# Attention stage of a two-layer inference step: unit order, value projection, scalings and first output chunks rearranged

## The chip, the cores and the metric

The kernel runs on one core of a Trainium2 chip. The metric is the device time of one execution in microseconds (us); every execution computes one whole step, loads of weights and stores of results included. The engines named below are TensorE (PE, matrix products and transposes; PEld is its weight loads), VectorE (DVE), ScalarE (ACT), GpSimd (POOL) and SyncE (SP, which issues the weight loads from memory). Each has a queue of its own and works through it in program order; engines wait for each other by semaphores.

## The reference, cut to what matters

The step runs 640 tokens (128 context tokens, 512 latent tokens) through two layers: retention and a gated ConvFFN, then windowed attention and a second ConvFFN. The change touches the attention of layer 1 only:

```
q, k, v = h @ wq, h @ wk, h @ wv           # 16 query heads, 4 key/value heads, 64 wide
context: s = q k^T * scale over the 128 context keys
latent:  block n of 128 queries sees the latent blocks n-1, n, n+1 (|distance| <= 128)
         and the 128 cached context keys; q and k are rotated (axial RoPE)
p   = softmax([s, sink])[..., :-1]          # one learned sink logit per head
out = (p v) reshaped to (tokens, 1024);  x = x + gate * (out @ wo)
```

All products are float32; projections are done as three products of a high and a low part (w_h, w_l and h_h, h_l), so one weight chunk is first cast to its high part by ACT (`hi`) and then split by POOL (`lo`).

## The kernel before, in words

**Units.** Attention is cut into 20 units (`UNITS`). A unit is one block of 128 tokens (n = 0 to 3 latent, n = 4 context) with four of the sixteen query heads. Two units with the same tokens make a pair that fills one output tile of the projection's input. A unit's keys come in blocks of 128 (`key_blocks`): latent blocks 1 and 2 have four, blocks 0 and 3 at the edges have three, the context block has one. Units run in the order n = 0, 1, 2, 3, 4, so the four context units come last.

**Steps of a unit u.** PE computes scores in two halves of two heads (`unit_scores`, L817 to L826, context L813), into the PSUM banks 0 to 3. DVE takes the row maximum of each half (`unit_max`, L1703 to L1708); ACT takes the exponentials and their sums (`unit_exp`, L1198, L1201); DVE adds the sink and takes the reciprocal (`unit_norm`, L1715, L1717); POOL multiplies all four heads by it (L1361). PE then transposes the probabilities, a key block at a time, into banks 4 to 6 (`unit_turn`, L838); DVE copies blocks 0 and 3 out of PSUM, ACT blocks 1 and 2 (`unit_pt`, L1727 and L1212); PE multiplies with the values, one key block after the other, into bank 7 (L857). The transposes of a fourth block come after the values of block 0. When a pair is done, ACT casts it to its high part (L1218) and DVE subtracts for the low part (`pair_rest`, L1734).

**Order of the queues.** It is written out by hand. PE runs in loop step u: scores of unit u+1, then the turns of unit u-1, then its values. DVE runs in its loop step u: the remainder of a finished pair (every second step), first maximum of unit u, normaliser of unit u-1, pT copy of block 0 of unit u-2, second maximum of unit u, pT copy of block 3 of unit u-2. ACT runs: cast of a finished pair, pT copies of unit u-2, both halves of exponentials of unit u. `pr` and `stat` have three buffers, `pT` has two; the scores have one set of banks, so the scores of a half of unit u+1 wait for the exponentials of that half of unit u.

**Before and after the units.** The value projection (`token_chunk`, L455) takes the two weight chunks one after the other, each over all five token tiles, one PSUM bank for each tile; ACT copies the tiles (L1182), casts two chunks of the output projection (`hi`), and issues five stores of new keys and values (L1188, L1189) before the first exponentials. The output projection (`out_proj`, L483) starts when all pairs have their remainders. It makes two halves of 512 columns; each half takes four weight chunks, each chunk five token tiles of six matmuls. Weight chunks come in a ring of four loaded (`raw`) and four split slots.

Of the kernel before, what the change touches and what calls it, by code (L numbers as in the profile page):

```python
# [23 lines left out]
P = 128  # L24
# [117 lines left out]
PT_AT = [sum(len(key_blocks(x // KVH)) for x in range(u)) for u in range(UNITS)]  # L142

PT_OF = [kb in PT_ACT for u in range(UNITS) for kb in range(len(key_blocks(u // KVH)))]
# [7 lines left out]
def build(nc, dr):  # L152
    with ExitStack() as ctx:
# [74 lines left out]
        def sT_hi(d, c0, c1):  # L228
# [53 lines left out]
        atile_done, av_evac, as_done, am_done, ae_done, ar_done, ap_done = (  # L282
            sem(n) for n in ("atile_done", "av_evac", "as_done", "am_done", "ae_done", "ar_done", "ap_done"))
# [53 lines left out]
        def out_bank(mh, t, last):  # L337

            if mh == 0:
                return (4 + t) % 8  # L340
            return (1, 2, 3, 0, 4)[t] if last else 1 + t
# [34 lines left out]
        def _(pe):  # L376
# [67 lines left out]
            def token_chunk(b, j, i, kc, ks, n_cols, bank, free):  # L444
# [3 lines left out]
                for t in range(TT):  # L448
# [10 lines left out]
                    elif last:  # L459
                        mm.then_inc(tile_done if n_cols == 512 else atile_done, 1)  # L460

            def out_proj(b, j0, i, tiles, xh, xl, ready, free, last=False, between=None):

                kcs = tiles // 2
                for mh in range(2):
# [3 lines left out]
                    for chunks in together:  # L469
# [4 lines left out]
                        for t in range(TT):  # L474
                            bank = out_bank(mh, t, last)
# [316 lines left out]
            for kc in range(2):  # L792
                def free(t):
                    if t == 4:
                        pe.wait_ge(aqk_evac, 9)
                token_chunk(b, 10 + kc, 0, kc, 4, KVH * HD, lambda t: (4 + t) % 8, free)
            pe.wait_ge(aqk_evac, 10)
            pe.wait_ge(av_evac, TT)
            pe.wait_ge(arope_done, 10)
            pe.wait_ge(at_in, 16 * AT_LOADS)  # L800
            pe.wait_ge(at_bf, 1)

            def unit_scores(u):

                n, p = u // KVH, u // 2 % 2
# [35 lines left out]

            def unit_values(u):

                kbs = key_blocks(u // KVH)
                pe.wait_ge(ap_done, u + 1)
                for kb in range(min(3, len(kbs))):
                    unit_turn(u, kb)
                if u % 2 == 0 and u >= 2:
                    pe.wait_ge(aolo_done, u // 2)
                for kb, src in enumerate(kbs):  # L850
# [4 lines left out]
                    for r in range(2):  # L855
                        kv = 2 * (u // 2 % 2) + r
# [1032 lines left out]
```

## Time and profile before

| | us |
|---|---|
| median of the runs (lowest, highest) | 2054.07 (2053.55, 2055.30) |
| the profiled execution | 2054.8 |
| its span, first to last instruction | 2053.0 |
| PE busy in the span | 1984.0 (97%) |
| DVE, ACT, POOL busy | 999.5, 663.4, 777.3 |
| value projection, units, first 60 matmuls of the output projection | 1359.7 to 1530.4 |

The profile is one execution. Times in the rows count from the span's start. A row of the timeline has start, duration, engine, source line, operation, the tiles that it writes and reads, their shape, how many instructions were merged into the row, and in brackets how long the engine sat idle before and what ended that. PEclk in a table by stretches is the TensorE clock that was granted, 1.00 for 2.4 GHz and 0.50 for 1.2 GHz.

### The profile page before, as it was taken

To read this page: it belongs to the slowest core of one execution; us is meant where nothing else is said; L and a number is where in the kernel's file an instruction comes from. 1 tells how busy PE (TensorE), PEld (TensorE's weight loads), DVE (VectorE), ACT (ScalarE), POOL (GpSimd) and SP (SyncE) were. 2 spreads that over 40 slices of the span, in tenths; PEclk is the share of its full clock that TensorE was granted. 3 is DMA by queue.
4 is the path that set the end of the run, shared out by engine and by line. 5 is a ranking of instruction groups with operands and counts; after the bars stand their busy time and mean duration, and the time that the engine had idled before them with its cause. 6 is when DMAs were issued, how large, how long until landed. Compare 5 with 4: busy or idle time off the path is not lost.

```text
span 2053.0 us, 29532 instructions
## 1 busy us (share of the span) xinstructions
PE 1984.0 (97%) x11280; PEld 1695.6 (83%) x11280; DVE 999.5 (49%) x1333; ACT 663.4 (32%) x1323; POOL 777.3 (38%) x535
## 2 busy tenths in 40 slices
PE   6999999999999999999999999988989999999998
PEld 4787887888698768998998998885558998998996
DVE  3423430432343047662564476656625673675475
ACT  5332223213222315331332234325525331332232
POOL 4342333234333325333223334438835333333332
PEclk9999999999999999999999999999989999999999
DMA  8421332232133203432432222520003322222221
GB/s 341 164 72 62 124 113 92 93 113 72 62 125 112 77 36 114 154 113 72 154 130 94 74 72 82 172 78 1 1 21 115 122 82 82 73 72 82 72 72 52
DMA packets 53558, 195.75 MB, mean 95 GB/s; under 512 B 5968, under 2 KB 7376, under 8 KB 52432
## 3 DMA queue, kind: packets, MB, share of 16 engines
q1 hardware_dynamic: 48096, 174.68, 25.2%
q10 hardware_dynamic: 5360, 19.65, 2.5%
q8 instruction: 71, 1.16, 0.2%
q14 instruction: 31, 0.25, 0.0%
HBM read 187.23 MB, written 7.08 MB: 95 GB/s over the span
## 4 chain that ended last, share of the span: by engine, by line
PE 85%; DVE 4%; issue 3%; POOL 3%; ACT 2%; DMA 1%; DVEq 1%; SPq 1%; ACTq 1%; POOLq 0%
PE ps L440 35%; PE ps L483 21%; PE ps L455 17%; PE ps L653 2%; PE ps L683 2%; PE ps L502 2%; PE ps L393 1%; DVE front L1386 1%; ACT pr L1198 1%; POOL pr L1361 1%; DMA first_w<-first_dram 1%; POOL h_l L1285 1%; PE ps L397 1%; PE ps L838 1%; PE ps L530 1%
## 5 line engine op out<-in xcount | busy, mean ns | idle before, releaser
L1242 POOL TENSOR_TENSOR w_l<-raw,w_h 128x1024 fp32r<-128x1024 f32 x232 | 567.6, 2449 | 1057.4 <-ACT w_h L887 1057.4
L440 PE MATMUL ps<-h_h,w_h 128*128 128x384 f32 (+1 forms) x1696 | 529.3, 312 | 0.0
L440 PE MATMUL ps<-h_h,w_l 128*128 128x384 f32 (+1 forms) x1696 | 523.1, 308 | 0.0
L440 PE MATMUL ps<-h_l,w_h 128*128 128x384 f32 (+1 forms) x1696 | 523.0, 308 | 0.0
L887 ACT CAST w_h<-raw 128x1024 fp32r<-128x1024 f32 x232 | 245.3, 1059 | 554.6 <-PE ps L483 290.6
L440 PEld LDWEIGHTS ps<-h_h,w_h 128*128 128x128 f32 x1696 | 321.2, 189 | 12.6 <-issue 10.8
L440 PEld LDWEIGHTS ps<-h_l,w_h 128*128 128x128 f32 x1696 | 321.4, 189 | 2.5 <-issue 2.4
L440 PEld LDWEIGHTS ps<-h_h,w_l 128*128 128x128 f32 x1696 | 321.1, 189 | 0.0
L1643 DVE SCALAR_TENSOR_TENSOR cc<-ca,vec,cc 128x641 f32<-128x641 f32 x88 | 223.4, 2538 | 14.3 <-issue 13.1
L455 PE MATMUL ps<-w_h,h_h 128*128 128x512 f32 (+1 forms) x520 | 199.8, 384 | 1.0 <-issue 1.0
L455 PE MATMUL ps<-w_l,h_h 128*128 128x512 f32 (+1 forms) x520 | 198.2, 381 | 0.0
L455 PE MATMUL ps<-w_h,h_l 128*128 128x512 f32 (+1 forms) x520 | 198.2, 381 | 0.0
L1431 DVE TENSOR_TENSOR ps<-ps,gate 128x512 f32<-128x512 f32 x110 | 76.2, 692 | 240.8 <-PE ps L483 240.7
L483 PE MATMUL ps<-w_h,m_h 128*128 128x512 f32 x440 | 171.3, 389 | 0.0
L483 PE MATMUL ps<-w_h,m_l 128*128 128x512 f32 x440 | 171.3, 389 | 0.0
L483 PE MATMUL ps<-w_l,m_h 128*128 128x512 f32 x440 | 171.3, 389 | 0.0
L1600 DVE SCALAR_TENSOR_TENSOR front<-ps,small,front 128x512 f32<-128x512 f32 x20 | 14.9, 747 | 211.0 <-POOL small L1261 211.0
L455 PEld LDWEIGHTS ps<-w_h,h_h 128*128 128x128 f32 x520 | 97.8, 188 | 23.3 <-issue 4.9
L455 PEld LDWEIGHTS ps<-w_h,h_l 128*128 128x128 f32 x520 | 97.8, 188 | 18.9
L455 PEld LDWEIGHTS ps<-w_l,h_h 128*128 128x128 f32 x520 | 97.8, 188 | 18.6 <-issue 0.2
L1361 POOL TENSOR_SCALAR pr<-pr,stat 128x384 f32<-128x384 f32 (+2 forms) x80 | 98.0, 1243 | 33.5 <-DVE stat L1717 33.5
L1641 DVE TENSOR_SCALAR cc<-ca,vec 128x641 f32<-128x641 f32 x88 | 60.5, 688 | 85.9 <-ACT ca L1125 83.9
(202 smaller groups left out, 2809.6 us busy)
## 6 DMA issues: line engine op xcount, KB each, us to landing
raw<-stream_dram SPq DMA_DIRECT2D x312, 512.0 KB, 3.5
first_w<-first_dram SPq DMA_DIRECT2D x16, 512.0 KB, 15.7
gate<-gate_b_dram ACTq DMA_DIRECT2D x4, 1024.0 KB, 4.8
S<-state_dram ACTq DMA_DIRECT2D x4, 1024.0 KB, 7.2
new_state_dram<-st_out ACTq DMA_DIRECT2D x8, 512.0 KB, 3.8
xt<-x_dram ACTq DMA_DIRECT2D x5, 512.0 KB, 9.9
y_dram<-front SPq DMA_DIRECT2D x5, 512.0 KB, 2.6
rope_t<-rope_t_dram ACTq DMA_DIRECT2D x4, 512.0 KB, 3.6
```

Source lines behind the costliest of these rows:

```text
L440: mm = nc.tensor.matmul(ps[:, banks + half, 0:width(half)], w, x[:, k, lo_hi(half)], start=(k == 0 and n == 0), stop=(k == KT - 1 and n == 2))
L455: mm = nc.tensor.matmul(ps[:, bank(t), 0:n_cols], x[:, k, t * P:(t + 1) * P], w, start=(k == 0 and n == 0), stop=(k == KT - 1 and n == 2))
L483: mm = nc.tensor.matmul(ps[:, bank, :], x[:, k, t * P:(t + 1) * P], w, start=(k == 0 and n == 0), stop=(k == tiles - 1 and n == 2))
L502: mm = nc.tensor.matmul(ps[32 * g:32 * g + 32, 4 + par, :], csil[:, k, :], raw[:, s, kk * 512:(kk + 1) * 512], start=(k < 4), stop=(k >= 4))
L653: mm = nc.tensor.matmul(out, x, w[:, c, :], start=(n == 0), stop=(stop and n == 2))
L683: mm = nc.tensor.matmul(ps[:, 6 + d, :], q[:, t, c * P:(c + 1) * P], S[:, d, t, :], start=False, stop=(t == 1))
L887: nc.scalar.copy(w_h[:, r, :], raw[:, s, :]).then_inc(hi_ready[r], 1)
L1242: nc.gpsimd.tensor_tensor(w_l[:, r, :], raw[:, s, :], w_h[:, r, :].bitcast(F32), ALU.subtract).then_inc(raw_used[s], 1)
L1361: op = nc.gpsimd.tensor_scalar(p, p, stat[:, u % 3, 5, g:g + 1], None, ALU.mult)
L1431: V.tensor_tensor(out, out, gate[:, int(t == 0), cols], ALU.mult)
L1641: V.tensor_scalar(c, a[:, 1:1 + CONV], tap[1], tap[3], ALU.mult, ALU.add)
L1643: V.scalar_tensor_tensor(out=c, in0=a[:, 0:CONV], scalar=tap[0], in1=c, op0=ALU.mult, op1=ALU.add)
```

## The change

- The units get an order of their own (`PAIRS`): pairs of block 0, then one context pair, block 1, the second context pair, block 2, block 3.
- PE: the value projection goes token tile by token tile through both weight chunks, two tiles to a bank (banks 4 to 6), and the scores of unit 0 are put behind its second tile. In the loop the turns of unit u-1 come ahead of the scores of unit u+1; the values stay behind them. Ahead of the last unit's turns PE computes the first output weight chunk for four token tiles (`out_early`), behind its values the second one; `out_proj` then takes only the fifth tile of these two. Output tile t stays in bank t for both halves, and the second half's tile waits for the residual of the first.
- POOL scales two heads of a unit, DVE the two others, directly behind the reciprocal. The turns wait for both.
- DVE: the pT copy of block 0 moves ahead of the first maximum.
- ACT: the value tiles are copied two at a time, the first copy ahead of unit 0's exponentials, the two others behind them; the five stores move behind the exponentials of unit 3; the casts of two output weight chunks move behind the last exponentials, and POOL's splits of them behind its last scaling.

```diff
 PT_ACT = (1, 2)
-PT_AT = [sum(len(key_blocks(x // KVH)) for x in range(u)) for u in range(UNITS)]
-PT_OF = [kb in PT_ACT for u in range(UNITS) for kb in range(len(key_blocks(u // KVH)))]
+PAIRS = ((0, 0), (0, 1), (4, 0), (1, 0), (1, 1), (4, 1), (2, 0), (2, 1), (3, 0), (3, 1))
+EARLY_PAIRS, EARLY_CHUNKS = 8, 2
+def unit_keys(u):
+    return key_blocks(PAIRS[u // 2][0])
+PT_AT = [sum(len(unit_keys(x)) for x in range(u)) for u in range(UNITS)]
+PT_OF = [kb in PT_ACT for u in range(UNITS) for kb in range(len(unit_keys(u)))]
...
-        def out_bank(mh, t, last):
+        def out_bank(mh, t, last, early=0):
+            if early:
+                return t
             if mh == 0:
...
                     elif last:
...
-            def out_proj(b, j0, i, tiles, xh, xl, ready, free, last=False, between=None):
...
+            def out_proj(b, j0, i, tiles, xh, xl, ready, free, last=False, between=None, early=0):
...
                         for t in range(TT):
-                            bank = out_bank(mh, t, last)
+                            if mh == 0 and chunks[0] < early and t < TT - 1:
+                                continue
+                            bank = out_bank(mh, t, last, early)
                             if chunks[0] == 0:
...
                                     between(t)
+            def out_early(b, kc):
+                s = weights(b, kc, 0)
+                for t in range(TT - 1):
+                    for kk in range(2):
+                        k = 2 * kc + kk
+                        wh, wl = (w[:, s, kk * 512:(kk + 1) * 512] for w in (w_h, w_l))
+                        for n, (x, w) in enumerate(((h_h, wh), (h_h, wl), (h_l, wh))):
+                            nc.tensor.matmul(ps[:, t, :], x[:, k, t * P:(t + 1) * P], w,
+                                             start=(k == 0 and n == 0), stop=False)
...
             pe.wait_ge(mods_done, ATT_ADA + 2)
-            for kc in range(2):
-                def free(t):
-                    if t == 4:
-                        pe.wait_ge(aqk_evac, 9)
-                token_chunk(b, 10 + kc, 0, kc, 4, KVH * HD, lambda t: (4 + t) % 8, free)
-            pe.wait_ge(aqk_evac, 10)
-            pe.wait_ge(av_evac, TT)
-            pe.wait_ge(arope_done, 10)
-            pe.wait_ge(at_in, 16 * AT_LOADS)
-            pe.wait_ge(at_bf, 1)
             def unit_scores(u):
-                n, p = u // KVH, u // 2 % 2
+                n, p = PAIRS[u // 2]
                 for g in range(2):
...
+            def unit_turns(u):
+                pe.wait_ge(ap_done, u + 1)
+                pe.wait_ge(apd_done, u + 1)
+                for kb in range(min(3, len(unit_keys(u)))):
+                    unit_turn(u, kb)
             def unit_values(u):
-                kbs = key_blocks(u // KVH)
-                pe.wait_ge(ap_done, u + 1)
-                for kb in range(min(3, len(kbs))):
-                    unit_turn(u, kb)
+                kbs = unit_keys(u)
                 if u % 2 == 0 and u >= 2:
...
                     for r in range(2):
-                        kv = 2 * (u // 2 % 2) + r
+                        kv = 2 * PAIRS[u // 2][1] + r
                         mm = nc.tensor.matmul(ps[64 * r:64 * r + 64, 7, 256 * (u % 2):256 * (u % 2) + 256],
                                               val[:, kv * HD:(kv + 1) * HD], pT[:, u % 2, kb, 256 * r:256 * r + 256],
                                               start=(kb == 0), stop=(kb == len(kbs) - 1))
                 mm.then_inc(apv_done, 1)
-            unit_scores(0)
+            slots = [weights(b, 10 + kc, 0) for kc in range(2)]
+            for t in range(TT):
+                for k in range(KT):
+                    at, s = slice(k % 4 * KVH * HD, (k % 4 + 1) * KVH * HD), slots[k // 4]
+                    for n, (x, w) in enumerate(((h_h, w_h), (h_h, w_l), (h_l, w_h))):
+                        mm = nc.tensor.matmul(ps[:, 4 + t // 2, 256 * (t % 2):256 * (t % 2) + 256],
+                                              x[:, k, t * P:(t + 1) * P], w[:, s, at],
+                                              start=(k == 0 and n == 0), stop=(k == KT - 1 and n == 2))
+                if t < TT - 1:
+                    mm.then_inc(atile_done, 1)
+                else:
+                    mm.then_inc(chunk_done, 2)
+                if t == 1:
+                    pe.wait_ge(aqk_evac, 10)
+                    pe.wait_ge(arope_done, 10)
+                    pe.wait_ge(at_in, 16 * AT_LOADS)
+                    pe.wait_ge(at_bf, 1)
+                    unit_scores(0)
+            pe.wait_ge(av_evac, 3)
             for u in range(UNITS + 1):
+                if u == UNITS:
+                    pe.wait_ge(ae_done, 2 * UNITS)
+                    pe.wait_ge(aolo_done, EARLY_PAIRS)
+                    out_early(SEG["att_o"], 0)
+                if u >= 1:
+                    unit_turns(u - 1)
                 if u + 1 < UNITS:
                     unit_scores(u + 1)
                 if u >= 1:
                     unit_values(u - 1)
+            out_early(SEG["att_o"], 1)
             pe.wait_ge(aolo_done, UNITS // 2)
-            pe.wait_ge(ae_done, 2 * UNITS)
-            out_proj(SEG["att_o"], 0, 0, KT, h_h, h_l, lambda kc: None, free_out(7, None), last=True,
-                     between=early_turns(3))
+            def free_att(mh, t):
+                if mh == 1:
+                    pe.wait_ge(res_done, 10 * 7 + t + 1)
+            out_proj(SEG["att_o"], 0, 0, KT, h_h, h_l, lambda kc: None, free_att, last=True,
+                     between=early_turns(3), early=EARLY_CHUNKS)
             ffn_phase(1, 8)
...
                 hi(b, j + RING, 0)
-            hi(b, 10 + RING, 0)
-            for t in range(TT):
-                if t == TT - 1:
-                    act.wait_ge(chunk_done, b.done(11, 0))
-                else:
-                    act.wait_ge(atile_done, t + 1)
-                nc.scalar.copy(av[:, t, :], ps[:, (4 + t) % 8, 0:KVH * HD]).then_inc(av_evac, 1)
-            hi(b, 11 + RING, 0)
-            act.wait_ge(aqk_evac, 10)
-            act.wait_ge(av_evac, 1)
-            for kv in range(KVH):
-                rows = slice(64 * (kv % 2), 64 * (kv % 2) + 64)
-                act.dma_start(dr["new_k"][kv], ak[rows, kv // 2, 0:NCTX]).then_inc(kv_stored, 16)
-            act.dma_start(dr["new_v"], av[:, 0, :]).then_inc(kv_stored, 16)
             def unit_exp(u, half):
...
                 act.wait_ge(am_done, 2 * u + half + 1)
...
+            def av_copy(x):
+                t, n = 2 * x, min(2, TT - 2 * x)
+                if x < 2:
+                    act.wait_ge(atile_done, t + n)
+                else:
+                    act.wait_ge(chunk_done, b.done(11, 0))
+                nc.scalar.copy(av[:, t:t + n, :], ps[:, 4 + x, 0:256 * n]).then_inc(av_evac, 1)
+            av_copy(0)
             for u in range(UNITS + 3):
+                if u in (UNITS, UNITS + 1):
+                    hi(b, u - UNITS + 10 + RING, 0)
                 if u >= 3 and u % 2 == 0:
                     act.wait_ge(apv_done, u - 2)
                     o = (u - 3) // 2
-                    nc.scalar.copy(h_h[:, (o % 2) * G:(o % 2) * G + G, tok_of(o // 2)],
+                    n, p = PAIRS[o]
+                    nc.scalar.copy(h_h[:, p * G:p * G + G, tok_of(n)],
                                    ps[:, 7, :].rearrange("p (g q) -> p g q", g=G)).then_inc(aohi_done, 1)
...
                         unit_exp(u, half)
+                if u == 0:
+                    for x in (1, 2):
+                        av_copy(x)
+                if u == 3:
+                    act.wait_ge(aqk_evac, 10)
+                    act.wait_ge(av_evac, 1)
+                    for kv in range(KVH):
+                        rows = slice(64 * (kv % 2), 64 * (kv % 2) + 64)
+                        act.dma_start(dr["new_k"][kv], ak[rows, kv // 2, 0:NCTX]).then_inc(kv_stored, 16)
+                    act.dma_start(dr["new_v"], av[:, 0, :]).then_inc(kv_stored, 16)
             out_act(SEG["att_o"], KT, 3)
...
                 if l == 0:
-                    for j in range(12):
+                    for j in range(10):
                         lo(SEG["att"], j + RING, 0)
                     for u in range(UNITS):
...
                         pool.wait_ge(ar_done, u + 1)
-                        for g in range(G):
+                        for g in range(2):
                             p = pr[:, u % 3, g, 0:w]
                             op = nc.gpsimd.tensor_scalar(p, p, stat[:, u % 3, 5, g:g + 1], None, ALU.mult)
                         op.then_inc(ap_done, 1)
+                    for j in (10, 11):
+                        lo(SEG["att"], j + RING, 0)
                     out_pool(SEG["att_o"], KT, 3)
...
                 V.reciprocal(st[:, 5, :], st[:, 5, :]).then_inc(ar_done, 1)
+                dve.drain()
+                for g in (2, 3):
+                    p = pr[:, u % 3, g, 0:P * len(unit_keys(u))]
+                    op = V.tensor_scalar(p, p, st[:, 5, g:g + 1], None, ALU.mult)
+                op.then_inc(apd_done, 1)
             def unit_pt(u, kb):
...
                     return
...
                 dve.wait_ge(aohi_done, o + 1)
-                at = slice((o % 2) * G, (o % 2) * G + G)
-                tok = tok_of(2 * o // KVH)
+                n, p = PAIRS[o]
+                at, tok = slice(p * G, p * G + G), tok_of(n)
                 V.tensor_tensor(h_l[:, at, tok], ps[:, 7, :].rearrange("p (g q) -> p g q", g=G),
...
                     pair_rest((u - 3) // 2)
+                if u - 2 < UNITS:
+                    unit_pt(u - 2, 0)
                 if u < UNITS:
                     unit_max(u, 0)
                 if 1 <= u <= UNITS:
                     unit_norm(u - 1)
-                if u - 2 < UNITS:
-                    unit_pt(u - 2, 0)
                 if u < UNITS:
```

## Rows read from the trace of the kernel before

**Rows 1.** Busy time of each engine by stretch; start:end, length, then engines.
```profile
1374.30:1381.70 7.40, 2.22 (x20) 1.30 (x20) 3.46 (x6) 3.95 (x8) 2.34 (x1) 0.86 0.39 106
1381.70:1395.00 13.30, 11.88 (x64) 7.46 (x64) 6.75 (x17) 5.90 (x20) 9.40 (x8) 0.56 0.01 2
...
1420.00:1460.00 40.00, 38.03 (x306) 21.76 (x304) 27.21 (x57) 23.38 (x67) 34.08 (x24) 1.00 0.01 1
...
1514.10:1530.40 16.30, 16.29 (x60) 13.27 (x61) 0.11 (x2) 1.05 (x1) 2.39 (x1) 0.83 0.10 33
```

**Rows 2.** Timeline of one unit with four key blocks, all engines.
```profile
1422.24 0.49 PE L817 MATMUL ps<-ck,aq 64*128 64x128 f32 x4
...
1423.74 1.22 DVE L1703 TENSOR_REDUCE stat<-ps 128x2 f32<-128x1024 f32 x1 [2.14 <-PE ps L826]
...
1424.94 1.48 PE L838 MATMUL ps<-cst,pr 128*128 128x128 f32 x12
...
1425.59 0.18 DVE L1717 RECIPROCAL stat<-stat 128x4 f32<-128x4 f32 x1
...
1425.86 6.18 POOL L1361 TENSOR_SCALAR pr<-pr,stat 128x512 f32<-128x512 f32 x4 [1.19 <-DVE stat L1717]
...
1426.29 1.22 DVE L1703 TENSOR_REDUCE stat<-ps 128x2 f32<-128x1024 f32 x1
...
1427.58 0.51 DVE L1705 SCALAR_TENSOR_TENSOR stat<-stat,nsink 128x2 f32<-128x2 f32 x1
...
1428.28 0.69 DVE L1727 COPY pT<-ps 128x512 f32<-128x512 f32 x1
...
1429.60 0.49 PE L817 MATMUL ps<-ck,aq 64*128 64x128 f32 x4
```

**Rows 3.** Timeline of units with three key blocks.
```profile
1395.21 0.49 PE L817 MATMUL ps<-ck,aq 64*128 64x128 f32 x4 [0.36 <-ACT pr L1198]
...
1396.39 0.96 DVE L1703 TENSOR_REDUCE stat<-ps 128x2 f32<-128x768 f32 x1 [2.60 <-PE ps L826]
...
1397.96 0.18 DVE L1717 RECIPROCAL stat<-stat 128x4 f32<-128x4 f32 x1
...
1398.24 4.90 POOL L1361 TENSOR_SCALAR pr<-pr,stat 128x384 f32<-128x384 f32 x4 [2.81 <-DVE stat L1717]
...
1466.05 0.49 PE L817 MATMUL ps<-ck,aq 64*128 64x128 f32 x4
...
1478.15 0.49 PE L817 MATMUL ps<-ck,aq 64*128 64x128 f32 x4
```

**Rows 4.** Timeline of context units.
```profile
1490.08 0.72 PE L813 MATMUL ps<-ak,aq 64*128 64x128 f32 x8
1490.62 0.42 DVE L1703 TENSOR_REDUCE stat<-ps 128x2 f32<-128x256 f32 x1 [1.33 <-PE ps L813]
...
1499.04 2.34 POOL L1361 TENSOR_SCALAR pr<-pr,stat 128x128 f32<-128x128 f32 x4 [3.85 <-DVE stat L1717]
```

**Rows 5.** Timeline around the first unit: ACT's cast and stores, first turns.
```profile
1374.66 1.05 ACT L887 CAST w_h<-raw 128x1024 fp32r<-128x1024 f32 x1
1374.74 3.74 ACTq L1188 DMA_DIRECT2D new_k_dram<-ak  x4
...
1390.62 2.78 PE L838 MATMUL ps<-cst,pr 128*128 128x128 f32 x12
```

**Rows 6.** Line 1641 of DVE (min/median/max ns), and one slow case with POOL beside it.
```profile
L1641 DVE TENSOR_SCALAR cc<-ca,vec x88: 602/616/2086, 806.3 to 2004.7; 128x641 f32<-128x641 f32 x88
...
827.97 2.08 DVE L1641 TENSOR_SCALAR cc<-ca,vec 128x641 f32<-128x641 f32 x1 [6.79 <-ACT ca L1125]
...
827.30 5.01 POOL L1242 TENSOR_TENSOR w_l<-raw,w_h 128x1024 fp32r<-128x1024 f32 x2 [14.18 <-ACT w_h L887]
```

**Rows 7.** Timeline of a pair's cast and remainder.
```profile
1444.53 0.58 ACT L1218 CAST h_h<-ps 128x512 fp32r<-128x512 f32 x1
...
1445.14 0.69 DVE L1734 TENSOR_TENSOR h_l<-ps,h_h 128x512 fp32r<-128x512 f32 x1 [1.45 <-ACT h_h L1218]
```

More of the change, by code:

```diff
@@ L281, in build @@
         at_in, at_bf, aqk_evac, arope_done = (sem(n) for n in ("at_in", "at_bf", "aqk_evac", "arope_done"))
-        atile_done, av_evac, as_done, am_done, ae_done, ar_done, ap_done = (
-            sem(n) for n in ("atile_done", "av_evac", "as_done", "am_done", "ae_done", "ar_done", "ap_done"))
+        atile_done, av_evac, as_done, am_done, ae_done, ar_done, ap_done, apd_done = (
+            sem(n) for n in ("atile_done", "av_evac", "as_done", "am_done", "ae_done", "ar_done", "ap_done", "apd_done"))
         apt_done, apt_act, apt_dve, apv_done, aohi_done, aolo_done = (
@@ L459, in token_chunk @@
                     elif last:
-                        mm.then_inc(tile_done if n_cols == 512 else atile_done, 1)
-            def out_proj(b, j0, i, tiles, xh, xl, ready, free, last=False, between=None):
+                        mm.then_inc(tile_done, 1)
+            def out_proj(b, j0, i, tiles, xh, xl, ready, free, last=False, between=None, early=0):
                 kcs = tiles // 2
@@ L1175, in _ @@
                 hi(b, j + RING, 0)
[L1176 to L1189 removed]
             def unit_exp(u, half):
[L1193 removed]
+                w, st = P * len(unit_keys(u)), stat[:, u % 3]
                 act.wait_ge(am_done, 2 * u + half + 1)
@@ L1204, in unit_pt @@
             def unit_pt(u, kb):
-                if u < 0 or kb >= len(key_blocks(u // KVH)):
+                if u < 0 or kb >= len(unit_keys(u)):
                     return
@@ L1353, in _ @@
                 if l == 0:
-                    for j in range(12):
+                    for j in range(10):
                         lo(SEG["att"], j + RING, 0)
                     for u in range(UNITS):
-                        w = P * len(key_blocks(u // KVH))
+                        w = P * len(unit_keys(u))
                         pool.wait_ge(ar_done, u + 1)
-                        for g in range(G):
+                        for g in range(2):
                             p = pr[:, u % 3, g, 0:w]
@@ L1429, in residual_tile @@
                     dve.wait_ge(chunk_done, b.done(j0 + (mh + 1) * tiles // 2 - 1, i))
-                out, cols = ps[:, out_bank(mh, t, last), :], slice(mh * 512, mh * 512 + 512)
+                out, cols = ps[:, out_bank(mh, t, last, EARLY_CHUNKS if o == 7 else 0), :], slice(mh * 512, mh * 512 + 512)
                 V.tensor_tensor(out, out, gate[:, int(t == 0), cols], ALU.mult)
@@ L1697, in unit_max @@
             def unit_max(u, half):
-                w, st = P * len(key_blocks(u // KVH)), stat[:, u % 3]
+                w, st = P * len(unit_keys(u)), stat[:, u % 3]
                 gs = slice(2 * half, 2 * half + 2)
-                at = 4 * (u % KVH) + 2 * half
+                at = 4 * (2 * PAIRS[u // 2][1] + u % 2) + 2 * half
                 dve.wait_ge(as_done, 2 * u + half + 1)
@@ L1717, in unit_norm @@
                 V.reciprocal(st[:, 5, :], st[:, 5, :]).then_inc(ar_done, 1)
+                dve.drain()
[3 more added lines that the diff above has]
+                op.then_inc(apd_done, 1)
             def unit_pt(u, kb):
-                if u < 0 or kb in PT_ACT or kb >= len(key_blocks(u // KVH)):
+                if u < 0 or kb in PT_ACT or kb >= len(unit_keys(u)):
                     return
```

1 line of the change is left out of this document (removed).

## The prediction, made before the result was known

> **What bounds the kernel now.** I looked first at busy time by stretch, because the change touches only the attention stage (1360 to 1530 us). The reader is to see three things in [rows 1]: TensorE (PE) is nearly full in the long middle (38.0 of 40 us), almost idle just after the value projection (2.2 of 7.4 us), and then runs at a mean granted clock of 0.56, mostly the low one of its two levels (1.2 of 2.4 GHz). Both ends can give; the middle has about 2 us in 40 of idle PE.
>
> Next I read the timeline of one unit with four key blocks, to learn what sets its 7.36 us (1422.24 to 1429.60, [rows 2]). It is a loop through DVE: scores start to row maximum 1.50; from there (1423.74) DVE runs first maximum, normaliser, first pT copy, second maximum, second pT copy until 1428.97, 5.23 us; the values of the fourth block need that copy, and 0.63 later the next scores start. 1.50 + 5.23 + 0.63 = 7.36. PE's turns (the transposes, 1424.94) and POOL's 6.18 us of scaling lie beside this loop. So a step placed between the values and the next maximum lengthens every unit, though PE has the work to do either way.
>
> **The change, part by part.** I count from the first turn to the 60th matmul of the output projection, 1390.62 [rows 5] to 1530.4 [rows 1]: 139.8 us now.
>
> *Scores inside the value projection.* The 120 value matmuls are only reordered: nothing (if the second weight chunk were not split yet, one POOL split, about 2.5 [rows 6]). Maximum and exponentials of unit 0 run under the last three token tiles. The projection ends about 2.2 later for the inserted scores (PE's busy time after 1374.3, [rows 1]), at 1376.5; its last copies hold the next scores until 1377.25. From there the loop below gives the first turn: 1.18 + 1.75 + 0.09 + 2.45 + 0.05 + 0.5 contention = 1383.2, so 7.4 earlier. The five stores that ACT issued there (3.74 for four, [rows 5]; the fifth I put at 0.6) leave this place, but go behind unit 3.
>
> *Turns ahead of scores, scaling on two engines.* The new order on PE is turns(u-1), scores(u+1), values(u-1). DVE's order still puts the first maximum of u+1 ahead of the normaliser of u, so turns(u-1), scores(u+1), maximum(u+1), normaliser(u), scaling(u), turns(u) is one serial chain per unit. Its terms:
> - turns 1.40 (12 transposes, the row's 1.48 without its tail, [rows 2]), 0.5 for a context unit's four;
> - scores start to maximum: 1.50 with four blocks [rows 2], 1.18 with three [rows 3], 0.54 for context [rows 4];
> - maximum to end of reciprocal: 2.03 [rows 2], 1.75 [rows 3], and 1.22 for context (1.75 less the shorter reduction, 0.96 to 0.42, [rows 3, 4]);
> - POOL's two of four heads: 3.09, 2.45, 1.17 [rows 2 to 4], and 0.14 for two handovers.
>
> Four blocks: 1.40 + 1.50 + 2.03 + 3.09 + 0.14 = 8.16. Three blocks: 6.92. Both exceed today's 7.36 and 6.05 (half of 1466.05 to 1478.15, [rows 3]), although POOL's part is halved.
>
> With four blocks a second path is longer. The fourth block's pT copy comes last on DVE, after normaliser, DVE's scaling (S) and second maximum, and the values wait for it: 1.40 + 1.50 + 2.03 + 0.08 + S + 1.65 + 0.69 + 0.63 = 7.98 + S. (1.65 is 1426.29 to 1428.28 less the 0.35 that the small operation at 1427.58 took beyond 0.16; the first pT copy now lies beside turns and scores.)
>
> S is not in the trace. A 641-wide tensor_scalar takes 0.616 when POOL is idle and 2.08 at 827.97, where it ended 0.36 after POOL's running instruction [rows 6]. Two of 512 therefore cost 0.85 (overlapped, free) to 3.3 (each behind a POOL instruction of 1.55). The small operation caught behind POOL's scaling lost only 0.35 [rows 2], nearer the low end: I take S = 1.6 (three blocks 1.4, context 0.7), and 0.5 (0.55 four blocks, 0.3 context) that POOL loses in turn; bounds 0 and 0.8.
>
> *The pair's remainder.* DVE's remainder (0.69) waits for ACT's copy (0.58), which follows the exponentials [rows 7], and now stands with the first pT copy ahead of the maximum. Every second step it can be late: +0.5 in steps 7 and 13, +0.4 in 9, +1.0 in 5. Bounds 0 and 1.0 each.
>
> *The stores.* ACT issues them after unit 3's exponentials, ahead of the copy that the remainder waits for: about 4.35 us. In step 3 the maximum of unit 4 starts 6.2 after turns(2), so the step is 6.2 + 1.22 + 2.59 + 0.5 = 10.5, where it would be 7.5 without them. Behind ACT's queue stand two pT copies, so PE idles some 4 us there.
>
> *Short units among others.* They now follow three- and four-block units, and their chain is shorter but still serial.
>
> Steps from turns(u-1) to turns(u), u = 1 to 18: 1, 2, 17, 18: 6.92 + 0.5 = 7.4; 3: 10.5; 4: 4.8; 5: 6.6; 6 and 12: 0.5 + 1.50 + 2.03 + 3.09 + 0.14 + 0.55 = 7.8; 7 and 13: 7.98 + 1.6 + 0.5 = 10.1; 8 and 14: 9.6; 9: 7.4; 10: 6.1; 11: 5.6; 15: 8.7; 16: 8.5 (9, 10, 15, 16 by the second path with the shorter scores). Sum 142.9.
>
> *Output chunks ahead of last values.* 60 matmuls at 0.227 (24 are 5.45, [rows 1] give 0.27 with the low clock in it). From turns(18): the last remainder but one stands behind a weight cast on ACT (1.05, [rows 5]), so values(18) starts at 4.3 and ends near 6.0; then 24 early matmuls 5.45, turns and values of the last unit 2.9, 24 more 5.45, the last token tile's 12, 2.7: 22.5. The later weight splits on POOL (5) lie beside these; uncovered they would cost that. Residual waits of the second half are met because each bank comes round 6.8 us later.
>
> New stretch: 142.9 + 22.5 = 165.4 against 139.8, so +25.6; start -7.4. Low clock: today it costs in the start and in the first matmuls of the projection; the new idles (3.8 before the first turn, 4 in step 3) lie below the 5.2 us after which it now falls [rows 1], and each fall would lengthen two steps by about 2. I take +2 (0 to 8). Sum +20.2 on the profiled execution's 2054.8: 2075.0; the median of the runs is 0.7 lower, so 2074.
>
> **The rivals.**
> 1. *Contention at its bound* (S = 3.3, clock falls twice): six steps longer by 1.7 (7, 8, 9, 13, 14, 15), 16 and 10 by 1.9 together, 12 in all: 2086, with the clock 2092. For it: the 2.08 at 827.97. Against it: the 0.35. The Trainium skill states this mechanism (SBUF — State Buffer, "Who interferes with whom"): VectorE in a 2-port mode, which a tensor_scalar can enter, and GpSimd exclude each other for a whole instruction. The row at 827.97 agrees with it; the short wait at 1427.58 behind a 1.55 us instruction doesn't. By it the sum would be the 2086 here.
> 2. *Scaling on DVE is free and the stores overlap.* Only the POOL chain counts, without contention: about 125.7 + 22.5 - 139.8 - 7.8 = +0.6: 2055. For it: only measured terms in the chain. Against: DVE cannot do two heads in no time.
> 3. *Faster:* the chain does not close because PE is the bound. Then units take today's 7.36 and 6.05 and context units PE's 1.8: 6 x 6.05 + 8 x 7.36 + 4 x 1.8 = 102.4, + 22.5 - 139.8 - 7.4 = -22.3: 2032. For it: PE full to 38 of 40 us. Against: the wait for POOL's scaling would have to end before the previous scores' maximum has been read, which DVE's order forbids. It decides if turns(u) start within 7.4 us of turns(u-1).
> 4. *The ends don't gain* (the projection's second weight chunk or the last copies are late): up to +5 on the forecast, inside its range.
>
> **How the numbers follow.** Forecast 0.64, rival 1 0.16, rival 2 0.10, rival 3 0.10; the fourth lies in the forecast. Predicted 2074; the forecast's own range is 2062 (S 0.85, no contention, no clock loss) to 2086. The range to hold 8 in 10 is 2054 to 2090: it leaves out rival 3 and the upper part of rival 1. Within 0.2% (what this measurement can't tell from no change, 2050 to 2058.2) lies most of rival 2: 0.09. Faster 0.11, slower 0.80.
>
> **What would show it.** In the profile of the changed kernel: turns(u) wait for POOL or stand behind values that wait for DVE's last pT copy; four-block units come about 9.6 apart, three-block units 7.4; PE's busy share in the middle falls from 0.95 to about 0.75; DVE's scaling operations take between 0.5 and 1.6 each; the first turn starts near 1383; after unit 3 ACT shows a hole of some 4 us; the 60th output matmul ends near 1550. It is wrong if four-block units come at 7.4 or less, or if the scores of u+1 start before the turns of u-1.

## The result, and the profile after

The changed kernel takes 2079.8 us (median of 4 runs, 2078.2 to 2082.5) where the kernel before, beside it on the same chip, takes 2054.7 (2053.6 to 2055.5): a ratio of 1.0124, 95% interval 1.0106 to 1.0141, so slower by 25 us. Its profiled execution has a span of 2078.3 against 2053.0, so +25.3.

Busy time by stretch, kernel after (start:end, length, then PE, PEld, DVE, ACT and POOL busy, granted clock, DMA share, GB/s):

```profile
1374.30:1381.70 7.40, 3.70 (x33) 2.56 (x31) 3.71 (x10) 1.67 (x6) 2.41 (x2) 1.00 0.00 0
1420.00:1460.00 40.00, 31.46 (x218) 18.99 (x216) 24.73 (x60) 18.45 (x55) 14.28 (x10) 0.87 0.00 1
1500.00:1520.00 20.00, 15.83 (x104) 9.84 (x102) 11.24 (x25) 7.75 (x24) 5.93 (x4) 0.83 0.00 0
```

Against [rows 1]: PE was busy 38.0 of 40 us in the middle, now 31.5, and its mean granted clock there fell from 1.00 to 0.87. POOL's work in it fell to less than half (34.1 to 14.3) and the stage still became longer.

Timeline of one four-block unit after (start, duration, engine, line, operation, count, and in brackets the idle time before it and what ended it):

```profile
1485.99 2.82 PE L851 MATMUL ps<-cst,pr 128*128 128x128 f32 x12
1487.14 0.69 DVE L1788 COPY pT<-ps 128x512 f32<-128x512 f32 x1 [1.99 <-PE ps L851]
...
1488.74 0.57 PE L830 MATMUL ps<-ck,aq 64*128 64x128 f32 x4
...
1490.33 1.23 DVE L1759 TENSOR_REDUCE stat<-ps 128x2 f32<-128x1024 f32 x1 [2.50 <-PE ps L839]
...
1492.17 0.18 DVE L1773 RECIPROCAL stat<-stat 128x4 f32<-128x4 f32 x1
...
1492.44 3.37 POOL L1415 TENSOR_SCALAR pr<-pr,stat 128x512 f32<-128x512 f32 x2 [7.39 <-DVE stat L1773]
1492.44 1.23 DVE L1777 TENSOR_SCALAR pr<-pr,stat 128x512 f32<-128x512 f32 x2
...
1493.60 1.21 DVE L1759 TENSOR_REDUCE stat<-ps 128x2 f32<-128x1024 f32 x1
...
1495.23 0.69 DVE L1788 COPY pT<-ps 128x512 f32<-128x512 f32 x1
...
1495.97 1.12 PE L874 MATMUL ps<-pT,av 128*64 128x256 f32 x4 [2.10 <-DVE pT L1788]
...
1497.03 0.90 PE L851 MATMUL ps<-cst,pr 128*128 128x128 f32 x3
```

The reader is to see three things. First the order that was forecast: turns, scores, first maximum, normaliser, scaling, second maximum, last pT copy, values, next turns, with nothing beside the chain that could shorten it: 11.04 us where [rows 2] has 7.36. Second, the two scalings start at the same instant on DVE and POOL and neither waits for the other to end: DVE's two take 1.23 and POOL's two 3.37 instead of 3.09 (half of 6.18, [rows 2]). Third, PE waits 2.10 for the last pT copy, and then the last values take 1.12, as the turns at 1485.99 took 2.82 behind a like wait; at the high level of the clock they take 0.65 and 1.53. They ran at the low one of its two levels.

### The profile page after: what moved, and what is told of

Same layout as the page of the kernel before. It is cut to its first block, busy times and chain, and to the rows that moved or that the text cites. A ratio compares the mean times of both kernels' runs of the same rounds, so it can differ in the third digit from the quotient of the medians.

```text
span 2078.3 us, 29554 instructions
## 1 busy us (share of the span) xinstructions
PE 1990.6 (96%) x11280; PEld 1701.5 (82%) x11280; DVE 1016.4 (49%) x1373; ACT 666.9 (32%) x1321; POOL 732.6 (35%) x495
## 3 DMA queue, kind: packets, MB, share of 16 engines
q8 instruction: 71, 1.16, 0.2%
## 4 chain that ended last, share of the span: by engine, by line
PE 86%; DVE 5%; issue 3%; POOL 3%; ACT 1%; DVEq 1%; ACTq 1%; DMA 0%; POOLq 0%
PE ps L451 36%; PE ps L496 20%; PE ps L466 16%; PE ps L677 2%; PE ps L707 2%; PE ps L526 2%; PE ps L851 2%; DVE stat L1759 1%; POOL pr L1415 1%; PE ps L404 1%; DVE front L1442 1%; POOL h_l L1339 1%; PE ps L884 1%; PE ps L408 1%; PE ps L546 1%
## 5 line engine op out<-in xcount | busy, mean ns | idle before, releaser
L451 PEld LDWEIGHTS ps<-h_h,w_h 128*128 128x128 f32 x1696 | 321.2, 189 | 12.6 <-issue 10.8
L1699 DVE SCALAR_TENSOR_TENSOR cc<-ca,vec,cc 128x641 f32<-128x641 f32 x88 | 223.5, 2539 | 14.2 <-issue 13.0
L466 PE MATMUL ps<-w_h,h_h 128*128 128x512 f32 x480 | 188.5, 393 | 1.0 <-issue 1.0
L466 PE MATMUL ps<-w_l,h_h 128*128 128x512 f32 x480 | 186.9, 389 | 0.0
L466 PE MATMUL ps<-w_h,h_l 128*128 128x512 f32 x480 | 186.9, 389 | 0.0
L466 PEld LDWEIGHTS ps<-w_h,h_h 128*128 128x128 f32 x480 | 90.1, 188 | 23.2 <-issue 4.8
L466 PEld LDWEIGHTS ps<-w_h,h_l 128*128 128x128 f32 x480 | 90.1, 188 | 19.0
L466 PEld LDWEIGHTS ps<-w_l,h_h 128*128 128x128 f32 x480 | 90.1, 188 | 18.6 <-issue 0.2
L1702 DVE SCALAR_TENSOR_TENSOR cc<-ca,vec,cc 128x641 f32<-128x641 f32 x88 | 92.0, 1045 | 13.5 <-issue 12.3
```

Of the source, the lines that this page charges most:

```text
L451: mm = nc.tensor.matmul(ps[:, banks + half, 0:width(half)], w, x[:, k, lo_hi(half)], start=(k == 0 and n == 0), stop=(k == KT - 1 and n == 2))
L466: mm = nc.tensor.matmul(ps[:, bank(t), 0:n_cols], x[:, k, t * P:(t + 1) * P], w, start=(k == 0 and n == 0), stop=(k == KT - 1 and n == 2))
L1699: V.scalar_tensor_tensor(out=c, in0=a[:, 0:CONV], scalar=tap[0], in1=c, op0=ALU.mult, op1=ALU.add)
L1702: V.scalar_tensor_tensor(out=c, in0=a[:, 2:2 + CONV], scalar=tap[2], in1=c, op0=ALU.mult, op1=ALU.add).then_inc(conv_done[l], 1)
```

## The experiments

Times are medians; the ratio is to the kernel before, run beside each on the same chip (its medians were 2052.5 to 2056.0, so kernels are compared by their ratios). "Steps" are the distances from one unit's first turn to the next one's in the profile. "The tail" is the time from the first turn of unit 18 to the start of the 60th matmul of the output projection.

**The order on PE, and who scales: four kernels.** The first takes back the order alone (of scores and turns on PE, and of DVE's first pT copy), with the scaling on both engines:

```
# PE                                     # DVE
 if u + 1 < UNITS: unit_scores(u + 1)     unit_max(u, 0); unit_norm(u - 1)
 if u >= 1: unit_turns(u - 1)             unit_pt(u - 2, 0)
 if u >= 1: unit_values(u - 1)            unit_max(u, 1)
```

> Theory (the order turns, scores, values closes one serial chain per unit, which sets 4-block steps of 8.0 plus DVE's scaling, 9.2 in the trace, and adds idle time in which TensorE's clock falls): with the scores of the next unit back ahead of the turns, and DVE's first pT copy back behind the normaliser, scaling still on both engines, the loop is the one of the kernel before plus DVE's two scalings, 7.36 + 1.2 = 8.6 a four-block step, about 6.8 a three-block step; TensorE idles less and the granted clock of 1420 to 1460 returns from 0.87 to about 0.97. Sum of steps 1 to 18 about 126 instead of 152: some 25 us less than the changed kernel, 2050 to 2060. Rival (the time went to the split of the scaling, to contention between DVE and POOL): the scalings stay, so the steps stay within 0.5 of the changed kernel's and the time within 5 us of 2080.

Measured: 2064.5, ratio 1.0062 (1.0045 to 1.0079), so some 13 us below the changed kernel (1.0124), but above the 2050 to 2060 that I had put. PE's clock in 1420 to 1460 is 1.00. Steps 1 to 18 sum to 126.4, where the theory said 126, but that sum agrees in part by luck: the eight four-block steps are 7.5 in the mean (6.2 to 9.3) and not 8.6, and the four context steps (4, 5, 10, 11) take 6.3 to 7.7, where the sum left some 4 each. The total falls by less than 25, because the first turn comes 2.6 later (the scores of unit 2 now stand ahead of it, and PE waits 1.70 for ACT ahead of them) and the tail takes 25 instead of 22. That makes 20.0 in the profiled execution, which was the fastest of its four (2060.1); why the median lies 4.4 above it isn't shown. The rival (no change) falls.

The second leaves the new order and gives POOL all four heads again:

```
-                        for g in range(2):     # POOL; DVE's scaling and PE's wait for it go
+                        for g in range(G):
```

> The changed kernel with POOL scaling all four heads again, turns still ahead of scores. Theory (POOL's scaling lies in the serial chain): a four-block step is 1.40 + 1.50 + 2.03 + 6.18 + 0.14 = 11.3, a three-block step 1.40 + 1.18 + 1.75 + 5.0 + 0.14 = 9.5; sum of steps 1 to 18 about 171 to 180, time 2103 to 2115. Rival (POOL's scaling lies beside the rest, and DVE's two scalings are what lengthens a unit): without them four-block steps fall from 9.2 to 8.0 and the time to 2065 to 2072.

Measured: 2122.5, ratio 1.0343 (1.0326 to 1.0360): 45 us above the changed kernel, more than the 2103 to 2115 forecast; the rival (faster than the changed kernel) falls. Its timeline shows why POOL now counts, from scores to the next turns:

```profile
1516.73 2.42 PE L851 MATMUL ps<-cst,pr 128*128 128x128 f32 x12 [3.41 <-POOL pr L1414]
...
1521.32 1.23 DVE L1758 TENSOR_REDUCE stat<-ps 128x2 f32<-128x1024 f32 x1 [3.14 <-PE ps L839]
...
1523.43 6.18 POOL L1414 TENSOR_SCALAR pr<-pr,stat 128x512 f32<-128x512 f32 x4 [6.75 <-DVE stat L1772]
...
1529.67 0.69 PE L851 MATMUL ps<-cst,pr 128*128 128x128 f32 x2 [3.40 <-POOL pr L1414]
```

PE's turns wait 3.4 us for POOL here, and 3.4 to 5.9 in all eight four-block units. The step is 12.9 where the sum gave 11.3. The twelve turns behind the wait take 2.42 here (2.4 to 2.8 in the others) instead of 1.53, at the low clock, which is 0.9 of the 1.6 between the two; the rest I have not split up. POOL's 6.18 is the same that lay beside the loop in [rows 2]; the order made it a term.

The third combines both edits: scores first, POOL scaling all heads.

> Scores ahead of turns and POOL scaling all four heads, as in the kernel before; what is left of the change is the scores inside the value projection, the short units among the others, the output chunks ahead of the last values and the stores behind unit 3. Theory (the turn order was the loss): units return to 7.36 and 6.05, about 111 for steps 1 to 18, the first turn comes near 1385 (POOL's four heads), the tail stays about 22: 2037 to 2048, so faster than the kernel before. Rival (the early scores, the stores and the short units lose what they should give): not below 2055.

Measured: 2049.8, ratio 0.9981 (0.9972 to 0.9991): below the kernel before, and 29 us below the changed one. But it missed its 2037 to 2048. Steps 1 to 18 sum to 121.7, not 111, and the trace says where: the four context steps (4, 5, 10, 11) take 6.0 to 7.2, where the 111 left some 4 each (111 less eight of 7.36 and six of 6.05), and step 3, with the stores, 7.8.

The four kernels make a table of ratios:

| | turns ahead of scores | scores ahead of turns |
|---|---|---|
| scaling on POOL and DVE | 1.0124 (changed kernel) | 1.0062 |
| scaling on POOL alone | 1.0343 | 0.9981 |

Splitting the scaling gains 2.2% in one column and loses 0.8% in the other. In the left one POOL's scaling is in the chain; in the right one DVE is ([rows 2]), and DVE's two scalings (1.23 in a four-block unit) are added to it. That they are the whole 0.8% isn't shown: the four-block steps are only 0.44 longer in the mean than without them, and of the 10.8 us between the two profiled executions up to the 60th output matmul 4.7 lie in steps 1 to 18, 4.2 in the tail and 1.9 ahead of the first turn (1.4 of these already ahead of the value projection). Neither edit has a worth of its own. Together they cost 1.4%, and that is more than the whole loss: the rest of the change gains 0.2%.

**The clock.** The changed kernel with matmuls whose result is not used, put where PE waited:

```
+            def fill(bank, col, n):
+                for _ in range(n):
+                    nc.tensor.matmul(ps[:, bank, col:col + P], identb[:], maskb[:, 0, :], start=True, stop=True)
             def unit_turns(u):
+                fill(4 + PT_AT[u] % 3, 0, FILL_TURNS.get(u, 0))
...
+                    if kb == 3:
+                        fill(4 + (PT_AT[u] + 1) % 3, 0, FILL_VALUES.get(u, 0))
```

> The changed kernel with small matmuls whose result is not used, put on TensorE where it waited for 1 to 3.5 us: 12 to 45 of them (0.057 us each at the high clock) ahead of nine units' turns, and 10 to 28 ahead of the last block's values of the eight four-block units. No wait is added or taken away. Theory (some 12 us of the loss are turns and last values that run at the low clock after such a wait): the granted clock of 1420 to 1460 goes from 0.87 to above 0.95, the turns of units 6, 7 and 13 to 16 take 1.5 instead of 2.6 to 2.8, four-block steps fall from 10.0 to 11.1 to about 9.2, and the time falls by 8 to 11 us, to 2069 to 2072. Rival (the low clock lies beside the chain and costs nothing; all of the loss is in DVE and POOL): the time stays within 2 us of 2080, or rises by the filler's overhang, up to 5 us.

Measured: 2069.4, ratio 1.0068 (1.0055 to 1.0082). Against 1.0124 that is 11.5 us less (7 to 16 by the two intervals), within the 2069 to 2072 that I had put. The same unit as above, and the middle stretch:

```profile
1477.41 1.53 PE L854 MATMUL ps<-cst,pr 128*128 128x128 f32 x12
...
1482.48 1.23 DVE L1788 TENSOR_SCALAR pr<-pr,stat 128x512 f32<-128x512 f32 x2
...
1483.85 1.74 PE L861 MATMUL ps<-maskb,identb 128*128 128x128 bf16 x28
...
1485.27 0.69 DVE L1799 COPY pT<-ps 128x512 f32<-128x512 f32 x1
...
1486.01 0.65 PE L885 MATMUL ps<-pT,av 128*64 128x256 f32 x4 [0.42 <-DVE pT L1799]
...
1486.59 0.66 PE L854 MATMUL ps<-cst,pr 128*128 128x128 f32 x4
```
```profile
1420.00:1460.00 40.00, 36.30 (x352) 23.54 (x350) 27.34 (x68) 19.25 (x59) 15.53 (x12) 1.00 0.00 1
```

The same waits end at the same pT copy, but PE was busy in them: clock 1.00, last values 0.65, turns 1.53, and the step is 9.18 where it was 11.04. So the changed kernel paid for its idle time a second time, in the matmuls behind it.

**The stores alone.** ACT's five stores moved behind the last pair's copy, else the changed kernel:

```
-                if u == 3:
-                    act.wait_ge(aqk_evac, 10)  ... five act.dma_start
+            act.wait_ge(aqk_evac, 10)          # the same block, behind the loop over units
```

> The changed kernel with its five stores issued by ACT behind the last pair's copy instead of behind unit 3; nothing else. Theory (ACT's 4 us of issuing hold up the pair's copy, and DVE's remainder and first maximum behind it): the step from unit 2's turns to unit 3's falls from 9.8 to 7.2 to 7.5 and the time by 2 to 3 us, to 2077 to 2078. Rival (the stores are hidden): within 0.5 us of the changed kernel.

Measured: 2080.1, ratio 1.0114 (1.0095 to 1.0134): by time it can't be told from 1.0124, and the 2077 to 2078 that I had put is not reached. The trace tells it: step 3 falls from 9.81 to 7.05, and step 4 from 6.06 to 4.62, because the turns of unit 3 no longer run at the low clock. Steps 1 to 18 sum to 148.2 instead of 152.0, but that execution's first turn came 2.8 later than in the changed kernel, which hides most of it. The delay lies ahead of the changed stage: the value projection starts at 1361.67 instead of 1358.83, and both executions take 23.19 from there to the first turn.

**Towards a better kernel.** On top of "scores first, POOL all heads", each kernel with the edits of those before it. First the stores late, as above, and DVE scaling two heads of unit 0 alone:

```
-                        for g in range(G):
+                        for g in range(2 if u == 0 else G):
+                if u == 0:                       # DVE, behind the reciprocal
+                    for g in (2, 3): V.tensor_scalar(...)
```

> Scores ahead of turns and POOL scaling all heads as in the third of these experiments (2049.8), with two edits: ACT issues the five stores behind its last pair's copy instead of behind unit 3, and DVE scales two heads of unit 0 alone, where nothing waits behind it on DVE. Theory (both stand in the chain): the first turn comes 2.3 earlier (1380.5 instead of 1382.8), the step over the stores falls from 7.8 to 6 or the one behind it by as much, 2 to 4 us less together: 2046 to 2048. Rival (both are hidden by the units behind them, or the stores now hold up the weight casts of the output projection): 2049 to 2051.

Measured: 2048.7, ratio 0.9969 (0.9958 to 0.9980), beside 0.9981: the intervals overlap, and the 2046 to 2048 that I had put was missed. The step over the stores is 5.94 instead of 7.84. The split of unit 0 shows no gain: the first turn comes at 1385.3 instead of 1382.8, not 2.3 earlier. The value projection of this execution starts 2.0 later (1359.3 instead of 1357.3). Counted from that start, POOL is done 2.25 sooner, but the turns now stand behind the scores of unit 2, for which PE waits 1.70 for ACT.

```
-PAIRS = ((0, 0), (0, 1), (4, 0), (1, 0), (1, 1), (4, 1), (2, 0), (2, 1), (3, 0), (3, 1))
+PAIRS = tuple((n, p) for n in range(5) for p in range(2))
-                return t
+                return (4, 0, 2, 3, 1)[t]        # banks; early chunks leave out tile 0
```

> As the one with late stores, and the four context units last again, as in the kernel before; the early output chunks then leave out token tile 0, whose heads come last, instead of tile 4, and ACT casts its two weight chunks behind unit 18's pT copies. Theory (a short unit has the same serial handovers as a long one, so among others it costs 6 to 7 us a unit where TensorE has 2 us of work; at the end the early chunks fill that time): steps 1 to 18 fall from about 121 to the 114.7 of the kernel before, the tail from 20.6 to 17 to 19; 7 to 11 us less, 2036 to 2041. Rival (short units among others keep TensorE busier; last, each ends in a wait of its own): 2047 or more.

Measured: 2046.6, ratio 0.9959 (0.9946 to 0.9973), 0.1% less and not 7 to 11 us. In the profile steps 1 to 18 sum to 115.5 as expected, but they had already been 117.3 in the kernel with the late stores, not 121, and the tail went from 20.6 to 21.4: PE's clock in 1500 to 1520 is 0.82, and its first output matmuls run at the low level. Steps and tail together gain about 1 us here, from the place of the short units and what moved with it.

```
-                if u == UNITS:                   # ahead of unit 19's turns
+                if u == UNITS - 1:               # ahead of unit 18's values
                     out_early(SEG["att_o"], 0)
```

> As the kernel with the short units last, with the first early output chunk one place earlier on TensorE: ahead of unit 18's values instead of behind them. Theory (there TensorE waits from the turns of unit 18 until unit 18's values, 1500.0 to 1502.3 in that kernel, and has the chunk's 24 matmuls at hand): the first output matmul starts at about 1500.2 instead of 1503.4, unit 18's values and unit 19's turns follow it without a wait, and the 60th output matmul ends 3 us earlier: a ratio to the kernel before of 0.994 to 0.995 (2043 to 2045 where before is 2056). Rival (the last pair's remainder and the second chunk's weights come late then, and the wait only moves): no change, 0.996.

Measured: 2044.0, ratio 0.9950 (0.9936 to 0.9963). The first output matmul starts at 1500.6 instead of 1503.4, the 60th 2.1 earlier: within the 0.994 to 0.995 that I had put.

```
+                fill(PT_AT[u], 26 if u == 15 else 0)               # ahead of the turns
+                fill(PT_AT[u] + 1, {16: 26, 17: 8}.get(u, 0))      # ahead of the values
```

> As the one before it, with 60 small matmuls whose result is not used in three waits of TensorE among the short units (26 ahead of unit 15's turns, 26 and 8 ahead of units 16's and 17's values). Theory (waits of some 2 us there bring the low clock into the turns of unit 15, 2.8 instead of 1.5 us, and into the first 9 output matmuls, 0.42 instead of 0.23 apart): the granted clock of 1480 to 1520 stays at 1.00 and the time falls by 2 to 4 us more, a ratio of 0.992 to 0.994. Rival (the low clock lies beside waits here): no change from the one before.

Measured: 2042.2, ratio 0.9942 (0.9928 to 0.9955): 0.6% below the kernel before, 1.8% below the changed one, at the edge of the 0.992 to 0.994 that I had put. The two stretches without the filler (first) and with it:

```profile
1480.00:1500.00 20.00, 13.49 (x93) 8.57 (x94) 10.51 (x38) 9.48 (x42) 12.52 (x17) 0.85 0.00 1
1500.00:1520.00 20.00, 19.22 (x82) 14.87 (x83) 3.08 (x8) 5.13 (x9) 8.17 (x7) 0.90 0.21 67
```
```profile
1480.00:1500.00 20.00, 15.32 (x158) 11.21 (x155) 10.51 (x38) 10.25 (x47) 13.23 (x18) 1.00 0.01 1
1500.00:1520.00 20.00, 19.22 (x91) 14.95 (x90) 3.09 (x8) 5.24 (x8) 10.18 (x8) 1.00 0.21 67
```

The clock stays at 1.00 and the 60th output matmul starts at 1516.6 instead of 1518.6. The median fell by as much, but the ratios' intervals overlap. That this kernel beats both is shown; what each of the last four edits gives is read from traces alone.

## Why the prediction was right, and where its sizes were not

2074 was forecast, 2079.8 measured, with the sign, the chain and the order of the terms as forecast. Two terms were mis-sized in opposite directions, and the filler kernel, whose clock stays up, separates them. That the total came within 6 us is in part luck: the two errors, -7.0 and +14.1 by the steps below, partly cancel. Steps from turns to turns, in us:

| step | forecast | after | after, with filler |
|---|---|---|---|
| 1, 2 (three blocks) | 7.4, 7.4 | 8.31, 7.21 | 7.22, 7.22 |
| 3 (stores) | 10.5 | 9.81 | 9.05 |
| 4, 5 (context) | 4.8, 6.6 | 6.06, 6.07 | 4.62, 6.07 |
| 6, 12 (context to four) | 7.8, 7.8 | 8.23, 7.64 | 7.64, 7.64 |
| 7, 8 (four blocks) | 10.1, 9.6 | 11.15, 10.30 | 9.20, 9.19 |
| 9, 10, 11 | 7.4, 6.1, 5.6 | 6.77, 5.90, 5.51 | 6.77, 5.91, 5.52 |
| 13, 14 (four blocks) | 10.1, 9.6 | 11.01, 11.04 | 9.20, 9.18 |
| 15, 16 | 8.7, 8.5 | 10.01, 10.10 | 8.52, 8.55 |
| 17, 18 (three blocks) | 7.4, 7.4 | 8.42, 8.49 | 7.21, 7.22 |
| sum | 142.9 | 152.0 | 135.9 |

- *Turns ahead of scores.* The chain was right: 7.98 + S with S = 1.23 is 9.21, and the filler kernel has 9.18 to 9.20. Three blocks: 6.92 and the 0.22 that POOL lost (2.67 where 2.45 was) make 7.14, measured 7.21 to 7.22.
- *Contention, over-sized.* The step that failed: I took S = 1.6 and 0.3 to 0.55 for POOL, between bounds of 0.85 to 3.3. The trace has 1.23 and 0.28. With the remainder below, the steps' sum is 7.0 less than forecast (142.9 to 135.9); 1.45 of that lies in step 3. Rival 1's condition, that one engine waits for the other's whole instruction, was not met. Here are the single instructions of the unit above (DVE's two, then POOL's two), and as the last line one of POOL's in the kernel where it scales all heads, with no DVE scaling beside it:

```profile
1492.44 0.49 DVE L1777 TENSOR_SCALAR pr<-pr,stat 128x512 f32<-128x512 f32 x1
1492.84 0.83 DVE L1777 TENSOR_SCALAR pr<-pr,stat 128x512 f32<-128x512 f32 x1
1492.44 1.83 POOL L1415 TENSOR_SCALAR pr<-pr,stat 128x512 f32<-128x512 f32 x1 [7.39 <-DVE stat L1773]
1494.26 1.56 POOL L1415 TENSOR_SCALAR pr<-pr,stat 128x512 f32<-128x512 f32 x1
1523.43 1.56 POOL L1414 TENSOR_SCALAR pr<-pr,stat 128x512 f32<-128x512 f32 x1 [6.75 <-DVE stat L1772]
```

POOL's first loses 0.27 and its second nothing, and DVE's second ends 0.6 before POOL's first does. By the Trainium skill (SBUF — State Buffer, "Who interferes with whom") a tensor_scalar in a 2-port mode and a GpSimd instruction exclude each other for the whole length of the one that is first. The trace doesn't show that for this pair: POOL lost 0.27 where DVE's first took 0.49, and DVE's second did not wait. Whether DVE was in such a mode no run shows. The 2.08 of [rows 6], beside another POOL operation, was the wrong row to bound this by.
- *The low clock, under-sized.* The step that failed: "I take +2 (0 to 8)". By the steps it cost 152.0 - 135.9 = 16.1 in the profiled executions (the filler kernel's was the fastest of its five), and 11.5 (7 to 16) by the medians. I thought of two idles, 3.8 and 4, and put them below "the 5.2 us after which it now falls [rows 1]". That 5.2 was misread: it is all the idle time of a stretch of 7.40. The trace of before has one wait of 4.74 in it, and the clock was at the low level from 1379.7 on, 2 us before that wait ended:

```profile
1379.70:1381.70 2.00, 0.00 (x0) 0.00 (x0) 0.02 (x1) 1.99 (x6) 0.00 (x0) 0.50 0.77 266
1381.73 0.80 PE L817 MATMUL ps<-ck,aq 64*128 64x128 f32 x4 [4.74 <-ACT pr L1198]
```

After the change the clock fell around shorter waits: six of the eight four-block units wait about 2.1 ahead of their last values, and after five of these values or turns ran low. A wait of that length was not a sure sign: the one of 2.08 ahead of 1397.54, in the next rows, left the turns at 1.53. I had computed that idle time myself (busy share 0.95 to 0.75) and did not price it.
- *The pair's remainder.* Forecast +0.5 in steps 7 and 13; with the clock up these steps are 9.20 like 8 and 14: nothing. It lay beside the turns and the scores.
- *The stores.* Forecast 3.0; measured 9.81 to 7.05 in step 3 alone, 2.8. The rows show the queue as predicted, ACT's copy behind the issues and DVE and PE behind the copy:

```profile
1397.26 0.55 ACTq L1278 DMA_DIRECT2D new_k_dram<-ak  x1
1397.54 1.53 PE L851 MATMUL ps<-cst,pr 128*128 128x128 f32 x12 [2.08 <-POOL pr L1415]
...
1400.53 0.60 ACTq L1279 DMA_DIRECT2D new_v_dram<-av  x1
1401.17 0.58 ACT L1262 CAST h_h<-ps 128x512 fp32r<-128x512 f32 x1 [2.66 <-issue]
...
1401.79 0.69 DVE L1795 TENSOR_TENSOR h_l<-ps,h_h 128x512 fp32r<-128x512 f32 x1 [4.64 <-ACT h_h L1262]
1402.40 0.68 DVE L1788 COPY pT<-ps 128x512 f32<-128x512 f32 x1
...
1403.23 0.79 PE L874 MATMUL ps<-pT,cv 128*64 128x256 f32 x4 [3.51 <-DVE pT L1788]
```

- *Start and tail.* First turn at 1382.0 (forecast 1383.2, [rows 5] 1390.62): 8.6 earlier instead of 7.4. Tail 22 from turns(18), as forecast (22.5).
- *Short units among others.* I priced them as part of the chain, which holds. In the kernels with scores first, putting them last again took 1.8 us from the steps and gave 0.7 back in the tail. But the price was too low for the order with scores first: there a context step among others takes 6.0 to 7.2.

The account on the profiled span: forecast +20.2; steps -7.0 at the high clock (contention, remainder and step 3) and +14.1 for the clock; start -1.2; tail -0.4: +25.7, measured +25.3.

Rival 2 (2055) and rival 3 (2032) fall: scaling on DVE is cheap but not free, and four-block turns with four-block scores between them came 10.3 to 11.2 us apart, not 7.4. What stays open is why the value projection of one execution starts up to some 4 us later than that of another (1357.3 to 1361.7 in the changed kernel and its variants), and how the 0.8% between the two kernels with scores first divides up.

## What to carry to other kernels

Write the per-unit loop down for the new order before asking what each operation costs: an operation beside the loop is free, the same operation inside it counts, and halving it can gain 2% in one order and lose 1% in the other. Then price the idle time that a longer loop gives TensorE: where it waits some 2 us in every unit, the matmuls behind the wait may run at the low clock, as they did here, so a term of the sum that seems exact at the high clock is a lower bound. And where the wait can't go, put useful work in it: the early output chunk, moved into such a wait, brought the 60th output matmul 2.1 us forward, and the mean clock of 1500 to 1520 rose from 0.82 to 0.90.

## What the hardware showed that was not expected

- The clock fell within a stage whose PE was busy 31.5 of 40 us: 0.87 on average there, with waits of about 2 us in each unit. The [rows 1] stretch with 38.0 of 40 busy kept 1.00.
- With 28 matmuls of 128 x 128 in bf16, 1.74 us in a wait of 2.1, the next values and turns ran at the high clock (0.65 and 1.53 us instead of 1.12 and 2.6 to 2.8).
- Two 512-wide tensor_scalars on DVE beside POOL's of the same size took 1.23 us together, and of POOL's two only the first slowed, from 1.56 to 1.83. In unit 16 (384 wide) POOL started 0.30 ahead: its first took 1.24, as without DVE beside it, and DVE's two took 1.16 instead of 0.99, so DVE did not wait for POOL's instruction to end either.
- ACT spends 0.55 to 1.0 us of its own time on issuing each store.
